# Full attention with one exponential over three PSUM banks instead of two

## The chip, the cores and the metric

The kernel runs on 8 cores of one Trainium2 chip, four on each die. All cores run the same program on their own share of the tokens. The metric is device time in microseconds (us) of the slowest core, as a median over runs. TensorE does the matmuls (its work stands as PE in the profile, its weight loads as PEld), ScalarE (ACT) the exponentials, VectorE (DVE) the rest of the arithmetic near PSUM, GpSimd (POOL) some arithmetic on SBUF and part of the DMA issues, SyncE (SP) the other DMA issues.

## The reference, cut to what matters

An encoder layer is applied to a prompt of 8192 tokens and to four samples of 2048 tokens. Eight heads ("a") use full attention over all keys and 16 meta tokens, with two key/value heads; eight heads ("b") use a window. This is the full attention, the only part that the change touches in substance:

```python
def global_gqa(q, k, v):
    G = N_HEADS_A // N_KV_A                      # 8 query heads, 2 key/value heads
    scale = HEAD_DIM ** -0.5                     # HEAD_DIM = 128
    def attend(qb):
        qg = qb.reshape(B, L, N_KV_A, G, HEAD_DIM)
        s = jnp.einsum('blkgd,bskd->bkgls', qg, k).astype(jnp.float32) * scale
        p = jax.nn.softmax(s, axis=-1).astype(v.dtype)
        o = jnp.einsum('bkgls,bskd->blkgd', p, v)
        return o.reshape(B, L, D_A)
```

Before it stand a norm, an input projection, a per-head norm and a rotary embedding; after it a gate `silu(z)` and the output projection with a residual.

## The kernel before, in words

Each core owns 1024 query tokens of the prompt and 1024 of a sample. `make_plan` writes one list of steps, in order, for the prompt (tag "p") and then for the sample (tag "s"): norms and projections for the window heads, window attention, keys and values of all tokens (`kvphase`), the queries' projection (`aproj`), full attention (`aattn`), and the output projection (`outproj`). Each engine's program walks that one list and issues the instructions that are its own, in that order; each engine works its queue first in, first out, and semaphores (one name each, a count that only grows) hold the engines together. Nothing else sets the order.

Full attention goes head by head (8) and by halves of 512 queries (2), so there are 16 **chunks** for each sequence. In a chunk the keys go by tiles of 128: 64 tiles for the prompt, 16 for the sample, and a last one of 16 meta keys. A **unit** is two tiles (one, of 16 keys, at the end): 33 units in a prompt chunk, 9 in a sample chunk. A unit has three steps. The **scores** (step `as`, L932) are one matmul for each tile, 128 keys x 512 queries into a PSUM bank of its own. The **exponential** (step `aexp`, L681, and L684 for the 16 meta keys) reads the unit's two banks in one instruction of 128x1024 and writes a buffer PT in SBUF in bf16. The **PV matmuls** (step `apv`, L945) are four for each tile (128x129, the 129th column sums the weights), which add into two banks psB over the whole chunk. The pipeline puts the scores of unit n ahead of the PV of unit n-2 in TensorE's queue.

PSUM has 8 banks: psA is six, psB two. In full attention the six are three pairs, taken in turn (`pair`, semaphores `pr0` to `pr2`, which count the exponentials that have read a pair): the scores of unit n wait until exponential n-3 has ended. PT has three buffers of its own, so exponential n also waits for the PV of unit n-3. At a chunk's end VectorE copies psB to a buffer OE (L839), and TensorE's next chunk waits for that copy (`oev`) ahead of its first PV.

During the prompt's attention GpSimd issues 32 casts of weights in HBM (L572), one every 15 units. After the attention the output is transposed (step `tr`) through two of the pairs of psA and is projected; other steps use the pairs and the sixth bank as well, and wait for their semaphores.

Of the kernel before, what the change touches and what calls it, by code (L numbers as in the profile page):

```python
# [7 lines left out]
BF16 = mybir.dt.bfloat16  # L8
ACT = mybir.ActivationFunctionType
# [54 lines left out]
def make_plan():  # L64
    P = Plan()
# [212 lines left out]

    def aattn(seq):
        nk = seq["nk"]  # L280
        units = []
        for h in range(8):
            for qc in range(2):
                for u in range(nk // 2 + 1):
                    units.append({"h": h, "qc": qc, "u": u, "cs": [2 * u, 2 * u + 1] if u < nk // 2 else [nk], "nk": nk, "end": u == nk // 2})

        def score(it):
            it["i"] = P.num("a")
            it["pair"] = P.num("apair") % 3
            P.add("as", it, asc=1)  # L290
            it["asc"] = P.get("asc")
            P.add("aexp", it, **{f"pr{it['pair']}": 1})
            it["exp"] = (f"pr{it['pair']}", P.get(f"pr{it['pair']}"))

        def apv(it):
            P.add("apv", it, pv=1)
            if it["end"]:
                P.add("aoev", {**it, "pv": P.get("pv"), "e": P.num("oe") % 2}, oev=1, rl=1, og=1)

        todo = [g for g in groups[26:34] + groups[34:50] + groups[50:58] if g not in cast_at] if seq["tag"] == "p" else []  # L300
        for n, _ in enumerate(pipe(units, [(0, score), (2, apv)])):
            if todo and n % 15 == 1:
                cast(todo.pop(0))
        for h2 in range(4):
            o = {"src": "OGA", "h2": h2, "pair": P.num("pair") % 2}
            P.add("tr", {**o, "og": P.get("og")}, xtr=1)
            o["xtr"] = P.get("xtr")
            P.add("trev", {**o, "pv_at": P.get("pv")}, **{f"pr{o['pair']}": 1})
# [25 lines left out]
    for seq in SEQS:  # L334
        p = seq["tag"] == "p"
# [13 lines left out]
        n = seq["slots"] + 1  # L349
# [32 lines left out]
def build_program():  # L382
    P = make_plan()
# [21 lines left out]
    with es:  # L405
# [18 lines left out]
        negc = place("negc", [128, 2], F32)  # L424
# [11 lines left out]
        o_og = area(16384)  # L436
        OGA = place("OGA", [128, 8, 1024], BF16, o_og)
        wkv = place("wkv", [128, 16, 512], BF16, o_og)
        o_x = area(24576)
        xf = [place(f"xf{i}", [128, D], F32, o_x + 8192 * i) for i in range(2)]  # L440
        xb = [place(f"xb{i}", [128, D], BF16, o_x + 16384 + 4096 * i) for i in range(2)]
        QTA = place("QTA", [128, 8, 1024], BF16, o_x)
        PT = [place(f"PT{i}", [128, 1024], BF16, o_x + 16384 + 2048 * i) for i in range(3)]
        PTB = [place(f"PTB{i}", [128, 768], BF16, o_x + 16384 + 1536 * i) for i in range(3)]
        o_r = area(66656)
        KAT = place("KAT", [128, 2, 8208], BF16, o_r)
# [23 lines left out]
        psA = es.enter_context(nc.psum_tensor("psA", [128, 6, 512], F32))  # L470
        psB = es.enter_context(nc.psum_tensor("psB", [128, 2, 512], F32))

        names = ["dcast", "dcr", "sh", "wsc", "dqr", "gq", "dc", "dcp", "ini", "iniA", "dwk", "xst", "xb", "xtr", "pr0", "pr1", "pr2", "proj", "ev0", "ev1", "vev", "qst", "qp", "qr",
                 "qt", "ttr", "tcp", "sc", "bex", "pv", "rl", "og", "asc", "oev"]
        names += [f"{n}{i}" for n in ("dxf", "dw", "dbias") for i in range(2)] + [f"{n}{i}" for n in ("drope", "dxr", "dout") for i in range(4)]
        sem = {n: es.enter_context(nc.semaphore(n)) for n in names}
# [145 lines left out]
        def act_program():  # L622
# [5 lines left out]
            for s in P.steps:  # L628
# [38 lines left out]
                elif kind == "bexp":  # L667
                    n = 128 * len(s["kts"])
                    ac.wait_ge(*s["add"])
                    ac.wait_ge("sh", 4)  # L670
                    ac.wait_ge("pv", s["pv_free"])
                    ac.wait_ge("xtr", at("xtr"))
                    ACTE.activation(out=(PTB3 if s["hp"] == 3 else PTB)[s["i"] % 3][:, 0:n], in_=(SB3 if s["hp"] == 3 else SB)[s["i"] % 2][:, 0:n], func=ACT.Exp, bias=negc[:, 1:2]).then_inc(sem["bex"], 1)  # L673
                elif kind == "aexp":
                    p = s["i"] % 3
                    ac.wait_ge("asc", s["asc"])
                    ac.wait_ge("pv", at("pv"))
                    ac.wait_ge("xtr", at("xtr"))
# [170 lines left out]
        def pe_program():  # L849
            pe, PE = Engine(nc.tensor), nc.tensor  # L850
            pe.wait_ge("dcp", 16)
            for s in P.steps:
                at = lambda n: s["at"].get(n, 0)
                kind = s["kind"]
                if kind == "tr":
                    p = s["pair"]
                    pe.wait_ge(f"pr{p}", at(f"pr{p}"))
                    if s["src"] in ("ZGB", "OGA"):
                        pe.wait_ge("og", s["og"])
                    else:  # L860
                        pe.wait_ge("xb", s["x"] + 1)
# [10 lines left out]
                elif kind in ("pj", "kv"):  # L872
                    pu = s["pu"]
                    pe.wait_ge(f"ev{pu}", at(f"ev{pu}"))
                    pe.wait_ge("pr2" if pu == 0 else "oev", at("pr2") if pu == 0 else at("oev"))
                    if kind == "kv":
                        pe.wait_ge("dwk", at("dwk"))
                        pe.wait_ge("wsc", at("wsc"))
# [25 lines left out]
                elif kind == "bs":  # L904
                    p, hl, b, i = s["pair"], s["hl"], s["b"], s["hp"] % 2
                    pe.wait_ge(f"pr{p}", at(f"pr{p}"))
                    pe.wait_ge("tcp", s["tcp"])
                    for n, kt in enumerate(s["kts"]):
                        ins = PE.matmul(pair_f(p)[:, n * 128:(n + 1) * 128], lhsT=KBT[i][:, hl, kt * 128:(kt + 1) * 128],  # L909
# [2 lines left out]
                elif kind == "bpv":  # L912
                    hl, i, pt = s["hl"], s["hp"] % 2, (PTB3 if s["hp"] == 3 else PTB)[s["i"] % 3]
                    pe.wait_ge("bex", s["bex"])
                    pe.wait_ge("og", at("og"))
                    pe.wait_ge("pr2", at("pr2"))
                    pe.wait_ge("ev0", s["z"][0])
                    pe.wait_ge("ev1", s["z"][1])
                    last = len(s["kts"]) - 1
# [1 line left out]
                        ins = PE.matmul(psOB, lhsT=pt[:, n * 128:(n + 1) * 128], rhs=VBE[i][:, kt, hl, 0:129], start=(n == 0), stop=(n == last))  # L921
                    ins.then_inc(sem["pv"], 1)
                elif kind == "as":
                    p, g = s["pair"], s["h"] // 4
                    pe.wait_ge(f"pr{p}", at(f"pr{p}"))
                    if s["i"] % (16 * (s["nk"] // 2 + 1)) < 3 or s["u"] == 0:
                        pe.wait_ge("tcp", at("tcp"))
                        pe.wait_ge("og", at("og") if p == 2 else 0)
                        pe.wait_ge("ev0", at("ev0"))
                    for i, c in enumerate(s["cs"]):  # L930
                        m = 128 if c < s["nk"] else 16
                        ins = PE.matmul(psA[:m, 2 * p + i, :], lhsT=KAT[:, g, c * 128:c * 128 + m], rhs=QTA[:, s["h"], s["qc"] * 512:(s["qc"] + 1) * 512],  # L932
                                        start=True, stop=True)
                    ins.then_inc(sem["asc"], 1)
                elif kind == "apv":
# [128 lines left out]
```

## Time and profile before

| | before |
|---|---|
| median of 2 runs | 2459.05 us (2458.59 to 2459.51) |
| the profiled execution, its own time | 2457.6 us |
| its span, slowest core (core 2) | 2456.6 us |
| spans of the 8 cores | 2447.4 to 2456.6 us |
| PE busy | 2241.8 us (91%) |
| PEld busy | 1647.0 us (67%) |
| ACT busy | 1470.4 us (60%) |
| DVE busy | 1020.9 us (42%) |
| mean granted TensorE clock of the cores | 0.983 to 0.987 |

All rows are those of core 2, the slowest. Busy time is the union of the instructions' times, so that overlapping neighbours are not counted twice: for L681 the mean of one is 1184 ns, and 640 of them are busy for 649.5 us. A row of the timeline merges equal neighbours: its second column reaches from the start of the first to the end of the last. The ends of matmuls are modelled, so their starts are the better guide.

### The profile page before, as it was taken

What the parts mean: (1) busy time and instruction counts of PE and PEld (TensorE: products, weight loads), DVE (VectorE), ACT (ScalarE), POOL (GpSimd) and SP (SyncE); (2) the same over time, 40 slices, a digit from 0 to 9 for tenths busy, and PEclk for the clock granted to TensorE, in tenths of its full rate; (3) what the DMA queues carried; (4) which work ended last, traced back from release to release, by engine and by line L of the source; (5) the groups of instructions that cost most, each with busy time, mean ns of one, the idle gap of its engine ahead of it and who ended that gap; (6) DMA issues with size and microseconds to landing.
All of it is one profiled execution on the core that took longest, in us unless ns stands there. A gap on an engine that the chain in (4) does not pass through costs nothing.

```text
span 2456.6 us, 58570 instructions; the slowest of 8 cores (2447.4 to 2456.6 us)
## 1 busy us (share of the span) xinstructions
PE 2241.8 (91%) x20964; PEld 1647.0 (67%) x20964; DVE 1020.9 (42%) x2265; ACT 1470.4 (60%) x3245; POOL 458.6 (19%) x713
## 2 busy tenths in 40 slices
PE   4799999799998999999999997899998998999999
PEld 3688888555554785555555565788877755775588
DVE  4654555587786710000000013434555466502222
ACT  3453454688886529999999962125345464449900
POOL 0000000167777710000000000000000057600000
PEclk8999999899999999999999999999999999999999
DMA  7563342567675333333343328752212131110066
GB/s 211 132 119 57 64 85 36 185 229 237 241 247 167 57 70 70 70 70 70 70 77 71 61 49 264 215 144 72 72 53 69 56 115 61 60 62 2 2 184 194
DMA packets 77340, 268.40 MB, mean 109 GB/s; under 512 B 8960, under 2 KB 54272, under 8 KB 54400
## 3 DMA queue, kind: packets, MB, share of 16 engines
q0 software_dynamic: 12336, 117.48, 21.9%
q1 hardware_dynamic: 46288, 130.38, 16.5%
q10 hardware_dynamic: 18432, 16.79, 2.0%
q8 instruction: 174, 2.85, 0.5%
q14 instruction: 110, 0.90, 0.1%
HBM read 324.42 MB, written 50.33 MB: 153 GB/s over the span
## 4 chain that ended last, share of the span: by engine, by line
PE 66%; DMA 11%; DVE 8%; issue 7%; ACT 6%; POOL 1%; DVEq 1%; ACTq 0%; SPq 0%; POOLq 0%
PE psB L895 18%; PE psA L895 17%; PE psB L945 14%; PE psA L932 11%; DMA xf<-xall 5%; ACT xb L636 3%; DVE xb L714 2%; DMA xf<-xloc_p 2%; PE psA L870 2%; DMA xres<-xloc_p 1%; DMA ws<-w_grp 1%; PE psA L909 1%; PE psB L902 1%; DMA y<-ysb 1%; DVE OE L839 1%
## 5 line engine op out<-in xcount | busy, mean ns | idle before, releaser
L681 ACT ACTIVATE PT<-psA,negc 128x1024 bf16<-128x1024 f32 x640 | 649.5, 1184 | 6.3 <-PE psA L932 3.9
L945 PEld LDWEIGHTS psB<-VAE,PT 128*128 128x128 bf16 (+1 forms) x5248 | 315.4, 97 | 274.3 <-issue 251.8
L895 PE MATMUL psB<-ws,xnT 128*128 128x256 bf16 x3584 | 435.5, 275 | 2.5 <-DMA ws<-w_grp 2.2
L895 PE MATMUL psA<-ws,xnT 128*128 128x256 bf16 x3584 | 433.7, 275 | 2.6 <-issue 0.5
L945 PE MATMUL psB<-VAE,PT 128*128 128x129 bf16 (+1 forms) x5248 | 406.5, 219 | 19.8 <-DVE OE L839 12.6
L932 PE MATMUL psA<-QTA,KAT 128*128 128x512 bf16 (+1 forms) x1312 | 393.5, 380 | 0.6 <-ACT OGA L666 0.6
L895 PEld LDWEIGHTS psA<-ws,xnT 128*128 128x128 bf16 x3584 | 344.6, 98 | 52.3 <-issue 10.5
L895 PEld LDWEIGHTS psB<-ws,xnT 128*128 128x128 bf16 x3584 | 345.8, 99 | 46.1 <-issue 3.9
L839 DVE COPY OE<-psB 128x516 f32<-128x516 f32 x32 | 22.2, 695 | 705.9 <-PE psB L945 705.9
L653 ACT ACTIVATE junk<-wk 128x128 bf16<-128x128 f32 x612 | 184.0, 301 | 199.6 <-DVE wk L768 190.9
L636 ACT ACTIVATE xb<-xf 128x2048 bf16<-128x2048 f32 x94 | 179.5, 1910 | 163.8 <-PE psA L870 59.4
L673 ACT ACTIVATE PTB<-SB,negc 128x768 bf16<-128x768 f32 (+1 forms) x128 | 117.5, 921 | 220.9 <-DVE SB L822 220.8
L822 DVE TENSOR_TENSOR SB<-psA,BIAS 128x768 f32<-128x768 f32 (+1 forms) x128 | 120.1, 939 | 209.2 <-PE psA L909 209.1
L569 POOL DMA_DIRECT2D ws<-wbf x39 | 21.9, 561 | 739.1 <-PE psB L895 389.6
L870 PE MATMUL psA<-identb,xb 128*128 128x128 bf16 x1504 | 103.6, 224 | 59.5 <-DVE xb L714 58.9
L714 DVE TENSOR_SCALAR xb<-xf,st 128x2048 bf16<-128x2048 f32 x94 | 121.6, 1293 | 75.2 <-ACT st L640 75.2
L895 PE MATMUL psB<-wkv,xnT 128*128 128x512 bf16 x656 | 149.9, 382 | 0.3
L895 PE MATMUL psA<-wkv,xnT 128*128 128x512 bf16 x656 | 149.8, 382 | 0.1
L870 PEld LDWEIGHTS psA<-identb,xb 128*128 128x128 bf16 x1504 | 92.1, 100 | 82.0 <-issue 77.4
L902 PE MATMUL psB<-identb,qt 128*128 128x128 bf16 x612 | 84.1, 219 | 61.4 <-DVE KBT L814 23.0
L606 POOL TENSOR_TENSOR wxg<-wk,gt 128x256 f32<-128x256 f32 x82 | 100.4, 1224 | 152.9 <-ACT wk L645 150.4
L793 DVE SCALAR_TENSOR_TENSOR qt<-wk,wst,gt 128x128 bf16<-128x128 f32 x320 | 97.3, 346 | 43.2 <-ACT wst L657 42.9
(96 smaller groups left out, 2558.7 us busy)
## 6 DMA issues: line engine op xcount, KB each, us to landing
xf<-xall SPq DMA_DIRECT2D x64, 1024.0 KB, 5.3
ws<-wbf POOLq DMA_DIRECT2D x39, 1024.0 KB, 5.1
wbf<-w_grp POOLq DMA_DIRECT2D x32, 1024.0 KB, 7.8
ws<-w_grp POOLq DMA_DIRECT2D x25, 1024.0 KB, 9.0
y<-ysb ACTq DMA_DIRECT2D x128, 128.0 KB, 4.9
xf<-xloc_p SPq DMA_DIRECT2D x14, 1024.0 KB, 6.8
xf<-xloc_s SPq DMA_DIRECT2D x10, 1024.0 KB, 6.5
rope<-rope_p SPq DMA_DIRECT2D x65, 128.0 KB, 5.2
```

What stands on the lines that cost most here:

```text
L606: POOL.tensor_tensor(out=heads(wxg[b][:]), in0=heads(wk[k][:]), in1=gt[:, s["g"], :].unsqueeze(1).broadcast_to([128, 2, 128]), op=ALU.mult ...
L636: ACTE.activation(out=xb[i][:], in_=xf[i][:], func=ACT.Square, accum_out=st[i][:, 0:1]).then_inc(sem["xst"], 1)
L653: ACTE.activation(out=junk[:, hs], in_=wk[k][:, hs], func=ACT.Square, accum_out=w[:, h:h + 1]).then_inc(sem["qst"], 1)
L673: ACTE.activation(out=(PTB3 if s["hp"] == 3 else PTB)[s["i"] % 3][:, 0:n], in_=(SB3 if s["hp"] == 3 else SB)[s["i"] % 2][:, 0:n], func=ACT ...
L681: ACTE.activation(out=PT[p][:].rearrange("p (a n) -> p a n", a=2), in_=psA[:, 2 * pr:2 * pr + 2, :], func=ACT.Exp, bias=negc[:, 0:1]).then ...
L714: DVE.tensor_scalar(out=xb[i][:], in0=xf[i][:], scalar1=st[i][:, 2:3], scalar2=None, op0=ALU.mult).then_inc(sem["xb"], 1)
L822: DVE.tensor_tensor(out=(SB3 if s["hp"] == 3 else SB)[i % 2][:, 0:n], in0=pair_f(s["pair"])[:, 0:n], in1=BIAS[s["hp"] % 2][:, s["cls"], s[ ...
L870: ins = PE.transpose(out=pair_bf(p)[:, c * 128:(c + 1) * 128], in_=blk, identity=identb[:])
L895: ins = PE.matmul(proj_bank(pu)[:, 0:n], lhsT=lhs, rhs=w[:, c, :], start=(c == 0), stop=(c == 15))
L902: ins = PE.transpose(out=psT[:, h * 128:(h + 1) * 128], in_=qt[s["k"] % 2][:, h * 128:(h + 1) * 128], identity=identb[:])
L932: ins = PE.matmul(psA[:m, 2 * p + i, :], lhsT=KAT[:, g, c * 128:c * 128 + m], rhs=QTA[:, s["h"], s["qc"] * 512:(s["qc"] + 1) * 512], start ...
L945: ins = PE.matmul(pso(j), lhsT=pt[:m, i * 512 + j * 128:i * 512 + (j + 1) * 128], rhs=VAE[:m, vpos(s, c), g, 0:129], start=(s["u"] == 0 an ...
```

## The change

A unit is three key tiles. A prompt chunk has 21 units of three tiles and a last one of one whole tile and the 16 meta keys; a sample chunk has 5 of three tiles and such a last one. The six banks of psA are two groups of three (`tri`, semaphores `tx0` and `tx1`), and the exponential reads three banks in one instruction of 128x1536; the last unit of a chunk has two exponentials, of 128x512 and 16x512. The three PT buffers grow from 1024 to 1536 columns. The casts are spread one every 11 units. The waits of other steps on these banks take in the new semaphores, and the scores' waits for what the stages before left in the banks name counts from the start of the attention.

```diff
     def aattn(seq):
         nk = seq["nk"]
+        begin = {"begin": {name: P.get(name) for name in ("tcp", "og", "ev0", "pr0", "pr1")}}
...
-                for u in range(nk // 2 + 1):
-                    units.append({"h": h, "qc": qc, "u": u, "cs": [2 * u, 2 * u + 1] if u < nk // 2 else [nk], "nk": nk, "end": u == nk // 2})
+                for u in range(nk // 3 + 1):
+                    units.append({"h": h, "qc": qc, "u": u, "cs": list(range(3 * u, min(3 * u + 3, nk + 1))), "nk": nk, "end": u == nk // 3, **begin})
 
         def score(it):
             it["i"] = P.num("a")
-            it["pair"] = P.num("apair") % 3
+            it["tri"] = P.num("tri") % 2
             P.add("as", it, asc=1)
             it["asc"] = P.get("asc")
-            P.add("aexp", it, **{f"pr{it['pair']}": 1})
-            it["exp"] = (f"pr{it['pair']}", P.get(f"pr{it['pair']}"))
+            P.add("aexp", it, **{f"tx{it['tri']}": 1})
+            it["exp"] = (f"tx{it['tri']}", P.get(f"tx{it['tri']}"))
...
-            if todo and n % 15 == 1:
+            if todo and n % 11 == 1:
...
-        o_x = area(24576)
+        o_x = area(25600)
...
-        PT = [place(f"PT{i}", [128, 1024], BF16, o_x + 16384 + 2048 * i) for i in range(3)]
+        PT = [place(f"PT{i}", [128, 1536], BF16, o_x + 16384 + 3072 * i) for i in range(3)]
...
-                    pr = s["pair"]
-                    if len(s["cs"]) == 2:
-                        ACTE.activation(out=PT[p][:].rearrange("p (a n) -> p a n", a=2), in_=psA[:, 2 * pr:2 * pr + 2, :], func=ACT.Exp,
-                                        bias=negc[:, 0:1]).then_inc(sem[f"pr{pr}"], 1)
-                    else:
-                        ACTE.activation(out=PT[p][:16, 0:512], in_=psA[:16, 2 * pr, :], func=ACT.Exp,
-                                        bias=negc[:16, 0:1]).then_inc(sem[f"pr{pr}"], 1)
+                    tri, n = s["tri"], len(s["cs"]) - s["end"]
+                    ins = ACTE.activation(out=PT[p][:, 0:512 * n].rearrange("p (a n) -> p a n", a=n), in_=psA[:, 3 * tri:3 * tri + n, :], func=ACT.Exp,
+                                          bias=negc[:, 0:1])
+                    if s["end"]:
+                        ins = ACTE.activation(out=PT[p][:16, 512 * n:512 * n + 512], in_=psA[:16, 3 * tri + n, :], func=ACT.Exp, bias=negc[:16, 0:1])
+                    ins.then_inc(sem[f"tx{tri}"], 1)
...
-                    pe.wait_ge("pr2" if pu == 0 else "oev", at("pr2") if pu == 0 else at("oev"))
+                    pe.wait_ge("tx1" if pu == 0 else "oev", at("tx1") if pu == 0 else at("oev"))
...
-                    p, g = s["pair"], s["h"] // 4
-                    pe.wait_ge(f"pr{p}", at(f"pr{p}"))
-                    if s["i"] % (16 * (s["nk"] // 2 + 1)) < 3 or s["u"] == 0:
-                        pe.wait_ge("tcp", at("tcp"))
-                        pe.wait_ge("og", at("og") if p == 2 else 0)
-                        pe.wait_ge("ev0", at("ev0"))
+                    p, g, begin = s["tri"], s["h"] // 4, s["begin"]
+                    pe.wait_ge(f"tx{p}", at(f"tx{p}"))
+                    pe.wait_ge("tcp", begin["tcp"])
...
-                        ins = PE.matmul(psA[:m, 2 * p + i, :], lhsT=KAT[:, g, c * 128:c * 128 + m], rhs=QTA[:, s["h"], s["qc"] * 512:(s["qc"] + 1) * 512],
+                        ins = PE.matmul(psA[:m, 3 * p + i, :], lhsT=KAT[:, g, c * 128:c * 128 + m], rhs=QTA[:, s["h"], s["qc"] * 512:(s["qc"] + 1) * 512],
```

TensorE's queue at the start of the prompt's attention and in the steady state, before. Scores are `psA<-QTA,KAT`, PV is `psB<-VAE,PT`; a row with waits is the first matmul of its step.

```order
L932 MATMUL psA<-QTA,KAT 128x512 [waits tcp,ev0]
L932 MATMUL psA<-QTA,KAT 128x512 x5
L945 MATMUL psB<-VAE,PT_72 128x129 [waits pr0,ev1]
L945 MATMUL psB<-VAE,PT_72 128x129 x7
L932 MATMUL psA<-QTA,KAT 128x512 x2
L945 MATMUL psB<-VAE,PT_73 128x129 [waits pr1]
L945 MATMUL psB<-VAE,PT_73 128x129 x7
```

The same place with the change (L937 is the scores, L950 PV):

```order
L937 MATMUL psA<-QTA,KAT 128x512 [waits tcp,ev0]
L937 MATMUL psA<-QTA,KAT 128x512 x5
L937 MATMUL psA<-QTA,KAT 128x512 [waits tx0]
L937 MATMUL psA<-QTA,KAT 128x512 x2
L950 MATMUL psB<-VAE,PT_72 128x129 [waits ev1]
L950 MATMUL psB<-VAE,PT_72 128x129 x11
L937 MATMUL psA<-QTA,KAT 128x512 [waits tx1]
L937 MATMUL psA<-QTA,KAT 128x512 x2
L950 MATMUL psB<-VAE,PT_73 128x129 x12
```

The wait for an exponential has moved from the PV matmuls to the scores that stand ahead of them: scores n and PV n-2 now need the same exponential, n-2.

TensorE's queue at the end of the first chunk, before; the 16x512 scores are those of the meta keys, and the wait for `oev` is the next chunk's first PV.

```order
L932 MATMUL psA<-QTA,KAT 16x512
L945 MATMUL psB<-VAE,PT_72 128x129 [waits pr0]
L945 MATMUL psB<-VAE,PT_72 128x129 x7
L932 MATMUL psA<-QTA,KAT 128x512 x2
L945 MATMUL psB<-VAE,PT_73 128x129 [waits pr1]
L945 MATMUL psB<-VAE,PT_73 128x129 x7
L932 MATMUL psA<-QTA,KAT 128x512 x2
L945 MATMUL psB<-VAE,PT_74 128x129 [waits pr2]
L945 MATMUL psB<-VAE,PT_74 128x129 x3
L932 MATMUL psA<-QTA,KAT 128x512 x2
L945 MATMUL psB<-VAE,PT_72 128x129 [waits pr0,oev]
```

The same place with the change:

```order
L937 MATMUL psA<-QTA,KAT 16x512
L950 MATMUL psB<-VAE,PT_73 128x129 x12
L937 MATMUL psA<-QTA,KAT 128x512 [waits tx0]
L937 MATMUL psA<-QTA,KAT 128x512 x2
L950 MATMUL psB<-VAE,PT_74 128x129 x12
L937 MATMUL psA<-QTA,KAT 128x512 [waits tx1]
L937 MATMUL psA<-QTA,KAT 128x512 x2
L950 MATMUL psB<-VAE,PT_72 128x129 x8
L937 MATMUL psA<-QTA,KAT 128x512 [waits tx0]
L937 MATMUL psA<-QTA,KAT 128x512 x2
L950 MATMUL psB<-VAE,PT_73 128x129 [waits oev]
```

The scores of the next chunk's first unit now wait for the last whole exponential of this one, and two units of scores, not three, stand ahead of the wait for `oev`.

ScalarE's queue at the same chunk end, before:

```order
L681 ACTIVATE PT_73<-psA,negc 128x1024 [waits asc,pv]
L684 ACTIVATE PT_74<-psA,negc 16x512 [waits asc,pv]
L681 ACTIVATE PT_72<-psA,negc 128x1024 [waits asc,pv]
```

And with the change:

```order
L681 ACTIVATE PT_74<-psA,negc 128x1536 [waits asc,pv]
L681 ACTIVATE PT_72<-psA,negc 128x512 [waits asc,pv]
L684 ACTIVATE PT_72<-psA,negc 16x512
L681 ACTIVATE PT_73<-psA,negc 128x1536 [waits asc,pv]
```

The last unit of a chunk has one exponential more than before, its last whole tile's.

## Rows read from the trace of the kernel before

**Rows 1.** The page: busy time by slice, in tenths; PEclk is the granted clock.
```profile
PE   4799999799998999999999997899998998999999
ACT  3453454688886529999999962125345464449900
PEclk8999999899999999999999999999999999999999
```
**Rows 2.** Busy time by window: both full attentions; PE, PEld, DVE, ACT, POOL, PEclk, DMA share.
```profile
926.70:1453.90 527.20, 517.88 (x5187) 306.94 (x5188) 30.18 (x90) 523.22 (x529) 15.28 (x32) 1.00 0.34 65
2189.90:2330.90 141.00, 131.65 (x1350) 82.67 (x1350) 30.17 (x90) 138.59 (x145) 0.00 (x0) 1.00 0.02 9
```
**Rows 3.** Timeline of ACT in the prompt's attention: start us, us, instruction, idle before it.
```profile
1190.60 3.12 ACT L681 ACTIVATE PT<-psA,negc 128x1024 bf16<-128x1024 f32 x3
1193.93 29.24 ACT L681 ACTIVATE PT<-psA,negc 128x1024 bf16<-128x1024 f32 x29 [0.20 <-PE psA L932]
1222.83 0.66 ACT L684 ACTIVATE PT<-psA,negc 16x512 bf16<-16x512 f32 x1
1223.50 3.12 ACT L681 ACTIVATE PT<-psA,negc 128x1024 bf16<-128x1024 f32 x3
...
1453.17 0.66 ACT L684 ACTIVATE PT<-psA,negc 16x512 bf16<-16x512 f32 x1
```
**Rows 4.** Timeline of ACT in the sample's attention, its first chunk.
```profile
2189.94 8.14 ACT L681 ACTIVATE PT<-psA,negc 128x1024 bf16<-128x1024 f32 x8
2197.92 0.66 ACT L684 ACTIVATE PT<-psA,negc 16x512 bf16<-16x512 f32 x1
2198.49 3.08 ACT L681 ACTIVATE PT<-psA,negc 128x1024 bf16<-128x1024 f32 x3
```
**Rows 5.** By line: duration ns min/median/max, first and last start us (L681: 928 to 1000).
```profile
L681 ACT ACTIVATE PT<-psA,negc x70: 1105/1178/1332, 927.7 to 999.5; 128x1024 bf16<-128x1024 f32 x70
...
L684 ACT ACTIVATE PT<-psA,negc x32: 662/662/662, 959.5 to 2330.2; 16x512 bf16<-16x512 f32 x32
```
**Rows 6.** Timeline from 1028.95 us: two units of TensorE and the exponential between.
```profile
1028.68 0.59 PE L932 MATMUL psA<-QTA,KAT 128*128 128x512 bf16 x2
...
1029.11 0.62 PE L945 MATMUL psB<-VAE,PT 128*128 128x129 bf16 x8
1029.43 1.11 ACT L681 ACTIVATE PT<-psA,negc 128x1024 bf16<-128x1024 f32 x1 [0.20 <-PE psA L932]
...
1029.57 0.59 PE L932 MATMUL psA<-QTA,KAT 128*128 128x512 bf16 x2
```
**Rows 7.** Timeline from 1031.45 us: the PV matmuls start after an exponential's end.
```profile
1030.44 3.11 ACT L681 ACTIVATE PT<-psA,negc 128x1024 bf16<-128x1024 f32 x3
...
1032.69 0.27 PE L945 MATMUL psB<-VAE,PT 128*128 128x129 bf16 x2
```
**Rows 8.** Timeline, a chunk's end: its last PV, VectorE's copy, the next PV.
```profile
1026.89 0.40 PE L945 MATMUL psB<-VAE,PT 16*128 16x129 bf16 x4
...
1027.39 0.69 DVE L839 COPY OE<-psB 128x516 f32<-128x516 f32 x1 [30.61 <-PE psB L945]
...
1028.23 0.61 PE L945 MATMUL psB<-VAE,PT 128*128 128x129 bf16 x8 [0.41 <-DVE OE L839]
```
**Rows 9.** Timeline at the start of the prompt's attention.
```profile
926.71 5.22 ACT L681 ACTIVATE PT<-psA,negc 128x1024 bf16<-128x1024 f32 x5
...
928.08 0.61 PE L945 MATMUL psB<-VAE,PT 128*128 128x129 bf16 x8 [1.93 <-ACT PT L681]
...
930.46 1.07 PE L945 MATMUL psB<-VAE,PT 128*128 128x129 bf16 x8
...
932.18 0.84 PE L945 MATMUL psB<-VAE,PT 128*128 128x129 bf16 x8
932.54 13.22 ACT L681 ACTIVATE PT<-psA,negc 128x1024 bf16<-128x1024 f32 x13 [0.61 <-PE psA L932]
```
**Rows 10.** Busy time by window at that start, columns as in rows 2.
```profile
929.00:933.00 4.00, 4.00 (x30) 2.85 (x30) 0.00 (x0) 3.39 (x4) 0.00 (x0) 0.57 0.61 131
933.00:937.00 4.00, 4.00 (x46) 2.76 (x44) 0.00 (x0) 4.00 (x5) 0.00 (x0) 1.00 0.02 4
```
**Rows 11.** The page: DMA issues, KB each, median us to landing.
```profile
wbf<-w_grp POOLq DMA_DIRECT2D x32, 1024.0 KB, 7.8
```

More of the change, by code:

```diff
@@ L471, in build_program @@
         psB = es.enter_context(nc.psum_tensor("psB", [128, 2, 512], F32))
-        names = ["dcast", "dcr", "sh", "wsc", "dqr", "gq", "dc", "dcp", "ini", "iniA", "dwk", "xst", "xb", "xtr", "pr0", "pr1", "pr2", "proj", "ev0", "ev1", "vev", "qst", "qp", "qr",
+        names = ["dcast", "dcr", "sh", "wsc", "dqr", "gq", "dc", "dcp", "ini", "iniA", "dwk", "xst", "xb", "xtr", "pr0", "pr1", "tx0", "tx1", "proj", "ev0", "ev1", "vev", "qst", "qp", "qr",
                  "qt", "ttr", "tcp", "sc", "bex", "pv", "rl", "og", "asc", "oev"]
@@ L857, in pe_program @@
                     pe.wait_ge(f"pr{p}", at(f"pr{p}"))
+                    pe.wait_ge("tx0", at("tx0"))
+                    pe.wait_ge("tx1", at("tx1"))
                     if s["src"] in ("ZGB", "OGA"):
@@ L906, in pe_program @@
                     pe.wait_ge(f"pr{p}", at(f"pr{p}"))
+                    pe.wait_ge("tx0", at("tx0"))
+                    pe.wait_ge("tx1", at("tx1"))
                     pe.wait_ge("tcp", s["tcp"])
@@ L915, in pe_program @@
                     pe.wait_ge("og", at("og"))
-                    pe.wait_ge("pr2", at("pr2"))
+                    pe.wait_ge("tx1", at("tx1"))
                     pe.wait_ge("ev0", s["z"][0])
@@ L923, in pe_program @@
                 elif kind == "as":
-                    p, g = s["pair"], s["h"] // 4
-                    pe.wait_ge(f"pr{p}", at(f"pr{p}"))
-                    if s["i"] % (16 * (s["nk"] // 2 + 1)) < 3 or s["u"] == 0:
-                        pe.wait_ge("tcp", at("tcp"))
-                        pe.wait_ge("og", at("og") if p == 2 else 0)
-                        pe.wait_ge("ev0", at("ev0"))
+                    p, g, begin = s["tri"], s["h"] // 4, s["begin"]
+                    pe.wait_ge(f"tx{p}", at(f"tx{p}"))
+                    pe.wait_ge("tcp", begin["tcp"])
+                    pe.wait_ge("og", begin["og"])
+                    pe.wait_ge("ev0", begin["ev0"])
+                    pe.wait_ge("pr0", begin["pr0"])
+                    pe.wait_ge("pr1", begin["pr1"])
                     for i, c in enumerate(s["cs"]):
                         m = 128 if c < s["nk"] else 16
-                        ins = PE.matmul(psA[:m, 2 * p + i, :], lhsT=KAT[:, g, c * 128:c * 128 + m], rhs=QTA[:, s["h"], s["qc"] * 512:(s["qc"] + 1) * 512],
+                        ins = PE.matmul(psA[:m, 3 * p + i, :], lhsT=KAT[:, g, c * 128:c * 128 + m], rhs=QTA[:, s["h"], s["qc"] * 512:(s["qc"] + 1) * 512],
                                         start=True, stop=True)
```

## The prediction

> **What bounds the kernel now.** I read the slices first [rows 1]: PE is near full nearly everywhere, ACT is at 9 only in two stretches. The windows of these two, the full attentions, show ACT busy for 523.2 of 527.2 us (99%) and 138.6 of 141.0 us (98%), TensorE at its full clock of 2.4 GHz (granted 1.00), DMA at 0.34 and 0.02 [rows 2]. PE reads 98% and 93% there as well, so a third view has to tell them apart: the timeline. In the steady state 29 exponentials start one after another in 28.90 us, 0.997 us each, with no gap [rows 3]. TensorE, where it has work waiting, needs 0.89 us for a unit (1028.68 to 1029.57: two scores 0.43, eight PV 0.46) [rows 6]. ScalarE sets the pace and TensorE waits 0.11 us in each unit. What the attention gains, the kernel gains: the stages around it follow one another on TensorE's queue.
>
> A chunk takes (1453.17-959.5)/15 = 32.91 us in the prompt and (2330.2-2197.92)/15 = 8.82 in the sample, from one meta exponential to the next [rows 3 to 5].
>
> **What an exponential costs.** A start-to-start distance is 0.997 us for two banks and 0.57 for one (the meta keys', 2197.92 to 2198.49) [rows 3, 4]. So a bank costs 0.427 and an instruction 0.143 on top. The durations agree: 1105 ns and 662 ns at least, 443 apart [rows 5]. Three banks: 0.143+3x0.427 = **1.424 us**, 0.475 a tile instead of 0.499. No row has three banks: the bounds are 1.50 (1.5 x 0.997, nothing of the fixed share saved) and TensorE's own pace, below. I take 1.424, since one bank against two shows the fixed share plainly. What else may differ is the end: durations grow from 1105 to 1332 ns in a run of exponentials [rows 5] while starts keep their distance, a lag of the end of up to 0.23 us. I count 1.105+0.427 = 1.53 us for one without lag and up to 0.2 of lag late in a chunk.
>
> The instructions removed give a second reading: 33 become 23 in a prompt chunk, 9 become 7 in a sample chunk, 192 in all, by 0.143 = 27.5 us. The Trainium skill (Trace Analysis, "Optimizing Scalar/DVE Operations") puts the access overhead of Scalar on PSUM at about 51 ns; by that the 192 would be worth an estimated 9.8 us; the measured distance of one bank to two speaks against it.
>
> **The two groups.** The scores of unit n now wait for exponential n-2, not n-3, and hold the PV of n-2 behind them in the queue. Handoffs: exponential end to first matmul 0.14 (second exponential of the row ends at 1030.44+3.11-1.00 = 1032.55, PV at 1032.69) [rows 7]; end of scores (1028.68+0.59) to exponential 0.16 [rows 6]. A score matmul takes 0.216 and the last one ends 0.38 after its start (0.59-0.216), so three end 0.81 after the first starts. From the start of exponential n to the earliest start of n+2: 1.53+0.14+0.81+0.16 = 2.64 us, against 2x1.424 = 2.85. **Slack 0.21**, which the lag eats at the end of a prompt chunk: I add 0.06 us for each of those.
>
> TensorE: three scores 0.65 and 12 PV at 0.057, 0.68, make 1.33 in a unit of 1.424; slack 0.10. It is never the bound, but a delay is worked off only at 0.1 us a unit, as before. PT: PV of unit n is done some 1.53+0.14+0.65+0.68+0.3 = 3.3 us after exponential n starts, and exponential n+3 wants its buffer at 4.27; no wait.
>
> **The chunk's end**, with t = 0 at the start of the last three-bank exponential. ACT then has the 128x512 (1.42) and the 16x512 (1.99), and is free at 2.56. The next chunk's first scores need the exponential that began at 0: ready at 1.53+lag+1.11, so 2.84 in the prompt (lag 0.2) and 2.70 in the sample (0.06). ACT stands 0.28 and 0.14 us. Further on: TensorE's first scores at 1.88, then PV, the second unit's scores at 3.21, the chunk's last PV (8 matmuls) 3.86 to 4.48. VectorE's copy to the next PV costs 1028.23-(1026.89+0.40) = 0.94 [rows 8], so that PV starts at 5.42. The third unit's scores go ahead of it (at 4.53, ready 5.50; ACT wants them at 5.69). The fourth unit's follow it at 6.10, ready 7.07; ACT wants them at 7.11. That is 0.04 to spare, where before the wait for the copy cost ACT 0.20 of idle time in each prompt chunk [rows 3]. The first stall replaces the second.
>
> **The sum.** Prompt chunk: 20x1.424+2.84+0.06 = 31.38, so 1.53 less; 15 of them 22.9. The last one has no successor: 32x0.997+0.66 = 32.56 becomes 21x1.424+0.57+0.66+0.06 = 31.19, 1.4 less. Sample: 4x1.424+2.70 = 8.40, 0.42 less, 15 of them 6.3; the last 8.64 becomes 8.35, 0.3 less. Together **30.9 us**.
> To be taken off: the first exponential of each attention waits for three scores instead of two, 2x0.22 = 0.4. Behind the last exponential stand 8 PV instead of 4, 2x0.23 = 0.5. At the prompt's start TensorE stands 1.93 us before the first PV, and from 929 to 933 us its clock is granted at 0.57, that is 4.0x0.43x2 = 3.4 us at 1.2 GHz; a unit there takes 1.72 us (930.46 to 932.18) and the first chunk lost (959.5-926.71)-32x0.997 = 0.9 us [rows 5, 9, 10]. With the change TensorE stands about 0.4 longer, then needs 2.65 for a unit at that clock; in 3.4 us it does 1.3 units where ACT would do 2.4, so 1.5 lost, 0.6 more.
> The rest I cost at nothing. The casts: 32 go in 342 of 352 units, the last issued 10 units (14 us) before the end where it was 62 units before; one lands in 7.8 us [rows 11], still inside; without that cover the next weight load would wait for the rest. The added waits of `tr`, `bs`, `pj` and PV of the window heads are on counts passed long before. The scores' wait on `begin` counts asks for the same events at the start. The moved SBUF areas cost nothing.
> Sum: 30.9-0.4-0.5-0.6 = 29.4 us. The profiled execution goes from 2457.6 to 2428.2; the median of the runs stands 1.45 above it, so the forecast is **2429.6 us**, 1.2% less.
>
> **Rivals.**
> 1. *The loop through two groups binds.* If end lag and handoffs come out more than 0.21 longer, each further 0.1 us costs 0.05 a unit, 448 units (22x16+6x16), 22 us. From 0.34 in all the gain is gone; in between lie 2430 to 2458. For it: the lag of 0.23 in [rows 5], and that exponentials of three banks may lag by half as much again. Against: the lag builds up over some 28 exponentials, and a late start resets it. Chance 0.09.
> 2. *Slower: TensorE's clock falls at the chunks' ends.* There TensorE stands 0.2 ahead of the third scores and 0.2 ahead of the PV behind the copy, and its queue's head now waits in every unit with only two groups behind it. A stretch at 1.2 GHz as in [rows 9, 10] costs 1.5 us. One in each of 32 chunks instead of one in the first: 31x1.5 = 46, so 2476; from 20 stretches on the change is a loss. The Trainium skill (TensorE: Matmul & The Clock Gate, "A second HAM failure mode: psum-queue depth-cycling") tells of a kernel that cycles through PSUM banks, idles briefly between groups of matmuls, and has its clock fall and rise again. Against: TensorE waited 0.11 in each unit and 0.41 at each chunk's end before too [rows 8], and the clock read 1.00 over both attentions [rows 2]; it now stands less. Chance 0.04.
> 3. *The fixed share isn't saved*, because the exponential pays per bank in a way that one and two banks don't show, or most of the 0.143 is no cost of the instruction. By the skill's 51 ns the chunks would give 10 us, 2449; by 1.50 for three banks nothing, 2459. Chance 0.05.
> 4. *More than forecast*: the stalls at the chunk's end and the late starts don't come (0.34 and 0.14 us, 15 times each, 7 us) and the clock stays up at the start: 2421. Chance 0.08.
> That the change doesn't do what it says is excluded by the instruction order: 128x1536 exponentials stand there.
>
> **Numbers.** The forecast has 0.74 and its own range is 2423 to 2437, from stalls of 0 to 0.5 us at 30 chunk ends. To hold 8 in 10 and take in the nearer halves of rivals 1 and 4, the range is 2419 to 2444. A measurement of this kernel can tell about 2% (49 us) from no change. Faster by more needs 2410, below TensorE's slack and every case here but an unseen one: 0.01. Slower by more needs 2508, a clock that falls again and again: 0.01. Within: 0.98.
>
> **What would show it.** Starts of L681 at 1.42 us distance; at 1.50, rival 3. ACT idle of 0.1 to 0.3 us ahead of a chunk's first exponential, put down to the scores; idle in every unit would be rival 1. The copy's wait no longer reaches ACT. PEclk 1.00 in the attentions but for the first 4 us; less, rival 2. Meta exponentials of the prompt 31.4 us apart, of the sample 8.4. The prompt's attention shorter by 24 us, the sample's by 6, all other stages unchanged within 1. A change in the other stages would make the forecast wrong without touching its steps.

## The result and the profile after

The changed kernel takes 2432.23 us in the median of 9 runs; its time is **0.9881 of the kernel before, 95% interval 0.9866 to 0.9896**: 1.2% or some 29 us faster. (Some executions are slow ones, in which the cores of a die run at a lower granted clock, 3 of these 9 and 4 of the 8 of the kernel before, whose median over all is 2480.82; the ratios leave them out, and so does every median from here on: 2459.38 before and 2430.16 after.) The profiled execution took 2431.86 us, 25.7 less than that of before; the mean of the eight cores' spans fell from 2452.5 to 2423.9 us, 28.6 less.

The page after, its slices (columns as in [rows 1]) and two of its groups (line, engine, tile, shapes, count, then busy us and mean ns of one, then idle time ahead):

```profile
PE   4799999799999899999999987799998898999999
...
ACT  3453444588787437999999952125345464449800
PEclk9999999899999999999999999999999999999999
...
L681 ACT ACTIVATE PT<-psA,negc 128x1536 bf16<-128x1536 f32 x448 | 619.5, 1512 | 4.3 <-PE psA L937 2.8
...
L950 PEld LDWEIGHTS psB<-VAE,PT 128*128 128x128 bf16 (+1 forms) x5248 | 330.2, 97 | 122.8 <-issue 29.3
```

ScalarE still fills both attentions; they are only shorter. The window of the prompt's, columns as in [rows 2], has it busy for 500.24 of 503.50 us, with the granted clock at 1.00:

```profile
928.10:1431.60 503.50, 498.00 (x5186) 338.95 (x5186) 30.18 (x90) 500.24 (x369) 15.54 (x32) 1.00 0.36 68
```

Its timeline in the sample's attention and in the prompt's, on core 3, the slowest (start us, us, instruction, idle ahead), shows the new pace:

```profile
2183.60 0.66 ACT L684 ACTIVATE PT<-psA,negc 16x512 bf16<-16x512 f32 x1
2184.24 7.87 ACT L681 ACTIVATE PT<-psA,negc 128x1536 bf16<-128x1536 f32 x6
2192.00 0.66 ACT L684 ACTIVATE PT<-psA,negc 16x512 bf16<-16x512 f32 x1
```
```profile
991.60 0.66 ACT L684 ACTIVATE PT<-psA,negc 16x512 bf16<-16x512 f32 x1
992.29 30.78 ACT L681 ACTIVATE PT<-psA,negc 128x1536 bf16<-128x1536 f32 x22
1022.81 0.66 ACT L684 ACTIVATE PT<-psA,negc 16x512 bf16<-16x512 f32 x1
1023.59 30.85 ACT L681 ACTIVATE PT<-psA,negc 128x1536 bf16<-128x1536 f32 x22
1054.26 0.66 ACT L684 ACTIVATE PT<-psA,negc 16x512 bf16<-16x512 f32 x1
...
1399.34 0.66 ACT L684 ACTIVATE PT<-psA,negc 16x512 bf16<-16x512 f32 x1
1400.39 30.75 ACT L681 ACTIVATE PT<-psA,negc 128x1536 bf16<-128x1536 f32 x22 [0.39 <-PE psA L937]
```

In a prompt chunk 21 three-bank exponentials and the one of 128x512 lie between 992.29 and the meta exponential at 1022.81. Less the 0.57 us of the 128x512, that is 29.95/21 = 1.426 us apiece; without one wait of 0.03 in each chunk it is 1.424. From the meta exponential to the next exponential there are 0.69 and 0.78 us where 0.57 is the distance of a ready one: a wait of 0.12 to 0.21 at the chunk's end (0.48 ahead of the last chunk, 1399.34 to 1400.39), and 0.07 in the sample (2183.60 to 2184.24). Every second prompt chunk is also longer within, mostly by 0.1 to 0.3 us, as the one from 1023.59 to 1054.26 (30.67 us, not 30.52), by one late exponential in its middle whose cause stays open. Most of these waits lie inside rows that the timeline merges, since the lag of the last end covers them. The meta exponentials stand (1430.87-960.0)/15 = 31.39 us apart in the prompt and (2301.18-2175.08)/15 = 8.41 in the sample, where they were 32.91 and 8.82 [rows 3 to 5]:

```profile
L684 ACT ACTIVATE PT<-psA,negc x32: 662/662/663, 960.0 to 2301.2; 16x512 bf16<-16x512 f32 x32
...
L681 ACT ACTIVATE PT<-psA,negc x50: 728/1551/1668, 928.2 to 999.5; 128x1536 bf16<-128x1536 f32 x48, 128x512 bf16<-128x512 f32 x2
```

The second row, of 928 to 1000 us, has the durations in ns (the minimum is a 128x512): those of the 128x1536 end at 1668.

The starts of both attentions have a stretch at the lower clock. The timeline and the windows (PE, PEld, DVE, ACT and POOL busy, PEclk, DMA) of core 3 at the sample's start, and the prompt's window:

```profile
2166.07 4.41 ACT L681 ACTIVATE PT<-psA,negc 128x1536 bf16<-128x1536 f32 x3
2167.75 0.81 PE L937 MATMUL psA<-QTA,KAT 128*128 128x512 bf16 x3 [2.47 <-ACT PT L681]
...
2170.41 1.51 PE L950 MATMUL psB<-VAE,PT 128*128 128x129 bf16 x12
2170.78 1.54 ACT L681 ACTIVATE PT<-psA,negc 128x1536 bf16<-128x1536 f32 x1 [0.30 <-PE psA L937]
...
2173.07 2.12 ACT L681 ACTIVATE PT<-psA,negc 128x1536 bf16<-128x1536 f32 x2 [0.75 <-PE psA L937]
```
```profile
928.00:932.00 4.00, 2.15 (x13) 1.51 (x14) 0.00 (x0) 3.89 (x4) 0.41 (x1) 0.75 0.77 131
932.00:936.00 4.00, 4.00 (x37) 2.61 (x36) 0.00 (x0) 2.97 (x3) 0.00 (x0) 0.82 0.62 131
2168.00:2174.00 6.00, 6.00 (x47) 3.77 (x45) 0.00 (x0) 4.95 (x4) 0.00 (x0) 0.72 0.16 64
```

TensorE stood 2.47 us ahead of the third unit's scores (1.93 ahead of the first PV before [rows 9]), and then 12 PV matmuls span 1.51 us instead of 0.84. From the first exponential to the first meta exponential the sample takes 2175.08-2166.07 = 9.01 us. Before it took 7.98 [rows 4], and the shorter chunk should have taken 5x1.424+0.57 = 7.69: 1.3 us are lost. The stretch is not new. Before, it stood at the prompt's start on 3 cores of 8 and at the sample's on 2 (not on core 2, the one shown); in this profile of the change it stands on 4 and on all 8.

### The profile page after: what moved, and what is told of

It is laid out like the page before. It is cut to its first block, busy times and chain, and to the rows that moved or that the text cites. A ratio compares the mean times of both kernels' runs of the same rounds, so it can differ in the third digit from the quotient of the medians.

```text
span 2430.7 us, 57705 instructions; the slowest of 8 cores (2417.9 to 2430.7 us)
## 1 busy us (share of the span) xinstructions
PE 2218.7 (91%) x20964; PEld 1683.2 (69%) x20964; DVE 1020.5 (42%) x2265; ACT 1443.6 (59%) x3053; POOL 458.7 (19%) x713
## 4 chain that ended last, share of the span: by engine, by line
PE 54%; ACT 17%; DMA 11%; issue 8%; DVE 7%; POOL 1%; DVEq 0%; ACTq 0%; SPq 0%; POOLq 0%
PE psB L897 18%; PE psA L897 17%; ACT PT L681 10%; PE psA L937 7%; PE psB L950 7%; DMA xf<-xall 5%; ACT xb L637 4%; DVE xb L714 2%; DMA y<-ysb 2%; PE psA L872 2%; DMA xf<-xloc_p 2%; PE psB L904 1%; DMA ws<-w_grp 1%; PE psA L913 1%; PE psA L925 1%
## 5 line engine op out<-in xcount | busy, mean ns | idle before, releaser
L681 ACT ACTIVATE PT<-psA,negc 128x1536 bf16<-128x1536 f32 x448 | 619.5, 1512 | 4.3 <-PE psA L937 2.8
L950 PEld LDWEIGHTS psB<-VAE,PT 128*128 128x128 bf16 (+1 forms) x5248 | 330.2, 97 | 122.8 <-issue 29.3
L950 PE MATMUL psB<-VAE,PT 128*128 128x129 bf16 (+1 forms) x5248 | 375.3, 220 | 6.0 <-DVE OE L839 5.6
L937 PE MATMUL psA<-QTA,KAT 128*128 128x512 bf16 (+1 forms) x1312 | 360.4, 380 | 6.5 <-ACT PT L681 5.2
L937 PEld LDWEIGHTS psA<-QTA,KAT 128*128 128x128 bf16 (+1 forms) x1312 | 102.1, 96 | 95.6 <-issue 17.5
```

Of the source, the lines that this page charges most:

```text
L681: ins = ACTE.activation(out=PT[p][:, 0:512 * n].rearrange("p (a n) -> p a n", a=n), in_=psA[:, 3 * tri:3 * tri + n, :], func=ACT.Exp, bias ...
L937: ins = PE.matmul(psA[:m, 3 * p + i, :], lhsT=KAT[:, g, c * 128:c * 128 + m], rhs=QTA[:, s["h"], s["qc"] * 512:(s["qc"] + 1) * 512], start ...
L950: ins = PE.matmul(pso(j), lhsT=pt[:m, i * 512 + j * 128:i * 512 + (j + 1) * 128], rhs=VAE[:m, vpos(s, c), g, 0:129], start=(s["u"] == 0 an ...
```

## The experiments

Each stands beside runs of the kernel before on its own chip. Unless said otherwise "the change" means the changed kernel.

**The change again.** 

> The change itself again, as the yardstick beside the others on the same chip: 0.988 of the kernel before, prompt chunks 31.3 to 31.5 us apart, sample chunks 8.40.

Measured: 0.9876 (0.9855 to 0.9896). On another chip, beside the last two kernels below:

> The change once more, as the yardstick on this chip for the two beside it: 0.988 of the kernel before within 0.002.

Measured: 0.9887 (0.9871 to 0.9903). The three sets of runs agree within their intervals.

**Is it the instruction?** The same units, groups and waits, the exponential in two pieces:

```diff
-                    ins = ACTE.activation(out=PT[p][:, 0:512 * n].rearrange("p (a n) -> p a n", a=n), in_=psA[:, 3 * tri:3 * tri + n, :], func=ACT.Exp,
-                                          bias=negc[:, 0:1])
+                    for lo, hi in ((0, min(n, 2)), (2, n)):
+                        if hi > lo:
+                            ins = ACTE.activation(out=PT[p][:, 512 * lo:512 * hi].rearrange("p (a n) -> p a n", a=hi - lo), in_=psA[:, 3 * tri + lo:3 * tri + hi, :], func=ACT.Exp,
+                                                  bias=negc[:, 0:1])
```

> The change with the same units, groups and waits, but each three-bank exponential in two instructions, 128x1024 and 128x512. If the instruction's fixed share is what the change saves: 0.997+0.57 = 1.567 us a unit, prompt chunk 34.2, sample chunk 9.1, 56 us slower than the change, 1.01 of the kernel before. Rival, the gain came from where the waits stand or from the larger units on TensorE: still 0.99.

Measured: 1.0135 (1.0117 to 1.0153), 2497.22 us; against the change's 0.988 that is some 62 us more. ScalarE's timeline of this kernel's slowest core; a merged row holds both shapes, under the first one's name, and L686 is its meta exponential:

```profile
1000.68 0.66 ACT L686 ACTIVATE PT<-psA,negc 16x512 bf16<-16x512 f32 x1
1001.66 33.94 ACT L683 ACTIVATE PT<-psA,negc 128x1024 bf16<-128x1024 f32 x43 [0.31 <-PE psA L939]
1035.15 0.66 ACT L686 ACTIVATE PT<-psA,negc 16x512 bf16<-16x512 f32 x1
```

21 units and the 128x512 fill 33.49 us, so a unit is (33.49-0.57)/21 = 1.568 as expected. The wait ahead of the next chunk came out larger, 1001.66-1000.68-0.57 = 0.41 us where the expected chunk of 34.2 leaves 0.15, and the chunk is 34.47. The kernel has 896 exponentials, 224 more than the kernel before; by 0.143 us that is 32 us, and it is some 33 us slower than before by the ratio. So the number of instructions accounts for the time on both sides, and larger units and moved waits alone bring nothing. With the distance of 1.424 us in the change itself, this settles rival 3.

**What do two groups cost?** The kernel before, its units of two tiles, in two pairs of banks:

```diff
-            it["pair"] = P.num("apair") % 3
+            it["pair"] = P.num("apair") % 2
```

> The kernel before with units of two tiles, but only two pairs of banks in turn instead of three: the price of two groups alone. Loop: 1.105+0.14+0.60+0.16 = 2.00 us for two units of 0.997, no slack, so starts 0.997 to 1.01 apart; at a chunk's end the next exponential waits for the last whole one (2.0 against 1.57 us, 0.43 of waiting) and 0.1 behind VectorE's copy. Prompt chunk about 33.05 to 33.4 (32.91 before), sample chunk 9.1 (8.82): 5 to 15 us slower than before. Rival, the group handoff costs nothing: same as before. Rival, it is the main cost: over 20 us slower.

Measured: 1.0059 (1.0043 to 1.0075), 15 us slower than before. Its ScalarE in the prompt and in the sample:

```profile
1030.04 0.66 ACT L684 ACTIVATE PT<-psA,negc 16x512 bf16<-16x512 f32 x1
1031.04 23.52 ACT L681 ACTIVATE PT<-psA,negc 128x1024 bf16<-128x1024 f32 x23 [0.34 <-PE psA L932]
1054.72 9.16 ACT L681 ACTIVATE PT<-psA,negc 128x1024 bf16<-128x1024 f32 x9 [0.16 <-issue]
1063.77 0.66 ACT L684 ACTIVATE PT<-psA,negc 16x512 bf16<-16x512 f32 x1
```
```profile
2246.96 0.66 ACT L684 ACTIVATE PT<-psA,negc 16x512 bf16<-16x512 f32 x1
2247.96 8.34 ACT L681 ACTIVATE PT<-psA,negc 128x1024 bf16<-128x1024 f32 x8 [0.33 <-PE psA L932]
2256.19 0.66 ACT L684 ACTIVATE PT<-psA,negc 16x512 bf16<-16x512 f32 x1
```

Chunks of 33.73 here (1063.77-1030.04) and 9.23. The prompt chunk shown is one of the longer ones: by VectorE's copies they are 33.43 apart in the mean. Both are at or a little above the upper end of what was expected, and so are the 15 us. The next chunk's first exponential comes 1.00 us after the meta one, not 0.57: the 0.43 of the reckoning to the hundredth. These 15 us are the price of two groups with units of two tiles, which leave the loop no slack. They are no term of the change, whose units are longer and whose waits at the chunk's end are 0.12 to 0.21 and 0.07 us.

**Is the chunk's end set by the two groups?** The end unit in one exponential, the meta bank with all its rows (those beyond 16 hold old scores, are not used):

```diff
-                    tri, n = s["tri"], len(s["cs"]) - s["end"]
+                    tri, n = s["tri"], len(s["cs"])
...
-                    if s["end"]:
-                        ins = ACTE.activation(out=PT[p][:16, 512 * n:512 * n + 512], in_=psA[:16, 3 * tri + n, :], func=ACT.Exp, bias=negc[:16, 0:1])
```

> The last unit of a chunk in one exponential of 128x1024 (0.997 us) instead of 128x512 and 16x512 (2 x 0.57 us); the rows of the meta bank beyond the 16 keys are read stale and never used. If the two groups set the chunk's end (the next chunk's first scores wait for the last three-bank exponential: 1.53+lag+1.11 = 2.65 to 2.8 us after its start), the 0.14 us saved turns into 0.14 more of waiting ahead of the next chunk: chunks stay at 31.3 to 31.4 and 8.40, time within 1 us of the change. Rival, only the number of instructions counts: 32 x 0.143 = 4.6 us faster.

Measured: 0.9864 (0.9841 to 0.9888) beside 0.9876 for the change on that chip, medians 2428.1 and 2430.9: not told apart, and too coarse to exclude 4.6 us. The traces do exclude it. VectorE's copies of psB, one at each chunk's end, give the chunk without any other trace of ScalarE; two neighbours of the change, then two of this kernel:

```profile
2194.47 0.70 DVE L839 COPY OE<-psB 128x516 f32<-128x516 f32 x1 [6.11 <-PE psB L950]
2202.87 0.69 DVE L839 COPY OE<-psB 128x516 f32<-128x516 f32 x1 [6.11 <-PE psB L950]
```
```profile
2194.65 0.70 DVE L837 COPY OE<-psB 128x516 f32<-128x516 f32 x1 [6.10 <-PE psB L948]
2203.04 0.70 DVE L837 COPY OE<-psB 128x516 f32<-128x516 f32 x1 [6.10 <-PE psB L948]
```

8.40 and 8.39 us. In the prompt the copies stand 31.3 us apart in both. ScalarE did 0.14 us less in each chunk and stood 0.14 us longer: the first scores of a chunk wait for the last whole exponential of the one before, whatever comes between.

**Is the lower clock at the start TensorE's stand?** Nine more score matmuls in the second unit of each attention, which write its own scores again (`p` is its group):

```diff
+                    if s["qc"] == 0 and s["h"] == 0 and s["u"] == 1:
+                        for i in range(9):
+                            c = s["cs"][i % 3]
+                            ins = PE.matmul(psA[:, 3 * p + i % 3, :], lhsT=KAT[:, g, c * 128:(c + 1) * 128], rhs=QTA[:, s["h"], s["qc"] * 512:(s["qc"] + 1) * 512],
+                                            start=True, stop=True)
                     ins.then_inc(sem["asc"], 1)
```

> Nine more score matmuls (1.9 us) that write the second unit's scores again, at the start of each full attention, where TensorE otherwise stands over 2 us before the first exponential ends. If that stand is what the stretch at 1.2 GHz follows from, the stretch goes: first prompt chunk 31.3 instead of up to 32.6, first sample chunk 8.4 instead of 9.6, 1.2 to 2.5 us faster than the change. Rival, the clock falls there whatever TensorE did: same stretches, and the second exponential perhaps 0.1 us later.

Measured: 0.9861 (0.9839 to 0.9884) beside 0.9876. The slowest core at the sample's start (timeline; then the window):

```profile
2165.13 2.10 PE L942 MATMUL psA<-QTA,KAT 128*128 128x512 bf16 x9
2166.07 7.85 ACT L681 ACTIVATE PT<-psA,negc 128x1536 bf16<-128x1536 f32 x6
2167.76 0.81 PE L937 MATMUL psA<-QTA,KAT 128*128 128x512 bf16 x3 [0.53 <-ACT PT L681]
...
2173.78 0.66 ACT L684 ACTIVATE PT<-psA,negc 16x512 bf16<-16x512 f32 x1
```
```profile
2164.00:2174.00 10.00, 9.18 (x75) 5.39 (x76) 0.00 (x0) 9.59 (x9) 0.53 (x1) 1.00 0.28 105
```

TensorE stands 0.53 us instead of 2.47, the clock stays at 1.00, and from the first exponential to the meta one it takes 7.71 us, not 9.01. The intervals of the two ratios overlap (medians 2427.1 and 2430.9), so it was run again:

> The nine extra score matmuls at each attention's start again. The first sample chunk is 1.2 us shorter on every core and the first prompt chunk 1.2 us shorter on those cores that had the stretch at 1.2 GHz: 1.2 to 2.5 us below the change. Rival, chance from run to run is larger than that: no order between the two.

Measured: 0.9877 (0.9857 to 0.9898) beside 0.9887 of the change on that chip, medians 2430.4 and 2434.1: the same order, the intervals overlap again. In the time of the slowest core the gain is within what changes from one run to the next. The mean of the eight cores' spans is steadier, and shows it: it fell from 2422.3 to 2420.4 us in the first pair and from 2425.6 to 2423.0 in the second, and in each pair the longest execution with the filled start lies below the shortest without. In the three profiles of the change (24 cores) the stretch stands at 14 of 24 starts of the prompt's attention and 23 of 24 of the sample's; in the three with the filled start, the one below included, at none of 48. What the nine matmuls take away is the stand, and they add work; the two can't be told apart here.

**How much room has TensorE?** One and four more matmuls of 128 columns in each unit:

```diff
+                    for _ in range(1):        # 4 in the second kernel
+                        c = s["cs"][0]
+                        ins = PE.matmul(psA[:, 3 * p, 0:128], lhsT=KAT[:, g, c * 128:(c + 1) * 128], rhs=QTA[:, s["h"], s["qc"] * 512:s["qc"] * 512 + 128],
+                                        start=True, stop=True)
                     ins.then_inc(sem["asc"], 1)
```

> One more score matmul of 128 columns (0.055 us, writes the same values again) in each unit. TensorE then needs 1.38 us of the 1.424 and the loop through two groups 2.70 of 2.85: 0 to 2 us slower than the change, chunk distance unchanged. Rival, TensorE is the real bound: 448 x 0.055 = 25 us slower.

> Four more score matmuls of 128 columns in each unit (0.228 us): TensorE needs 1.556 us for a unit and passes ScalarE's 1.424. Prompt chunk 21 x 1.556 + 1.11 + 0.4 = 34.2, sample chunk 9.3: some 60 us slower than the change, and ScalarE stands 0.13 us ahead of each exponential. Rival, TensorE has much more room than the 0.10 us that its rows show: less than 20 us slower.

Measured with four: 2495.28 us in the one execution of four that the rule given with the result leaves in (so there is no ratio), 63 more than the change's profiled one. Copies of its VectorE, a prompt chunk apart:

```profile
1032.83 0.69 DVE L839 COPY OE<-psB 128x516 f32<-128x516 f32 x1 [31.93 <-PE psB L954]
1067.09 0.69 DVE L839 COPY OE<-psB 128x516 f32<-128x516 f32 x1 [31.98 <-PE psB L954]
```

34.26 us; 34.2 was expected (9.40 in the sample, 9.3 expected). Measured with one: 0.9922 (0.9893 to 0.9951) beside 0.9876, 12 us more in the medians. **That expectation missed.** ScalarE in its sample chunks:

```profile
2212.82 0.66 ACT L684 ACTIVATE PT<-psA,negc 16x512 bf16<-16x512 f32 x1
2213.53 7.98 ACT L681 ACTIVATE PT<-psA,negc 128x1536 bf16<-128x1536 f32 x6
2221.39 0.66 ACT L684 ACTIVATE PT<-psA,negc 16x512 bf16<-16x512 f32 x1
```

And TensorE in the chunk before, from the PV behind VectorE's copy on (L941 is the extra matmul):

```profile
2207.69 0.84 PE L954 MATMUL psB<-VAE,PT 128*128 128x129 bf16 x12
...
2208.37 0.81 PE L937 MATMUL psA<-QTA,KAT 128*128 128x512 bf16 x3
...
2209.07 0.84 PE L954 MATMUL psB<-VAE,PT 128*128 128x129 bf16 x12
...
2209.75 0.81 PE L937 MATMUL psA<-QTA,KAT 128*128 128x512 bf16 x3
```

A chunk of 8.57 here where the change has 8.40; the six exponentials take 7.86 from the first start to the meta one's (7.76 in the change, 2184.24 to 2192.00), and 0.07 more lies ahead of them. The steady state has the room (1.38 of 1.424 us), but the place behind VectorE's copy had none: the prediction's own reckoning left 0.04 us there. In this trace the fourth exponential of a sample chunk, the first whose scores follow that PV, starts 1.57 us after the third (2207.82 and 2209.39), in the change 1.45: 0.12 of the 0.17. Behind the copy TensorE then goes from unit to unit in 1.38 us (2208.37 to 2209.75), with no pause for an exponential before the end of the sample chunk; it catches up 0.04 a unit, which a short chunk has not enough units for. In the prompt the chunks are some 0.2 longer. In the mean of the eight cores the two attentions are 6.1 us longer than the change's beside it. The rest lies in stages that the edit doesn't touch, and such a difference is no effect of an edit: the stretch ahead of the prompt's attention, the same in all versions of the change, took from 922.4 to 925.6 us in the mean of the cores of the profiled executions.

**Both edits together**, the merged end unit and the filled start:

> Both edits: the end unit in one exponential and the filled start. If the chunk's end is set by the two groups, merging adds 0 to 0.5 us to what the filled start gives: 1.5 to 3 us below the change, 0.986 to 0.987 of the kernel before. Rival, the merge is worth 4.6 us of its own: 6 to 7 us below the change.

Measured: 0.9856 (0.9833 to 0.9878), median 2427.3 us, beside 0.9887 (2434.1) for the change. It is the lowest ratio of all, a little below the 0.986 to 0.987 expected, and the 6.8 us between the medians is what the rival gave. The traces don't bear the rival out: in the mean of the cores its two attentions take 636.4 us together, 638.5 in the change beside it and 636.4 and 637.1 with the filled start alone. That is 2.1 us for both edits, within the 1.5 to 3 expected, and 0 to 0.7 for the merge; the rest of the 6.8 lies outside the attentions. The intervals overlap, so in the time of the slowest core a gain over the change is likely and not shown.

## Why the prediction was right or wrong

**The bound, and the price of an exponential: right.** ScalarE sets the pace; three banks cost 1.424 us as reckoned from one and two. The split kernel shows that this is the source of the gain. The time fell by 29 us, where 192 instructions by 0.143 give 27.5. The Trainium skill (Perfetto Trace Analysis, "Optimizing Scalar/DVE Operations") has about 51 ns as the access overhead of Scalar on PSUM, by which the 192 would be worth an estimated 10 us. The trace does not agree: for the distance of these instructions its 0.143 us is the figure.

**The two groups: right in kind.** The slack in the steady state held, and rival 1 did not come. The chunk's end is where they cost, and the merged end shows why.

**The chunk's end: right in place, the sizes off a little, and the sum partly by luck.** 0.28 us ahead of the next chunk was forecast in the prompt and 0.12 to 0.21 measured, 0.14 in the sample and 0.07 measured. The lag had been put at 0.2: the durations in a chunk run from 1.53 to 1.67 us, a lag of 0.14. In turn the fourth unit, for which 0.04 to spare was reckoned, comes 0.03 late. The chunks, 31.38 and 8.40 forecast, are 31.39 and 8.41 apart. For the prompt that match is luck: a chunk with the waits that were reckoned alone takes 31.30 (992.29 to 1023.59), and the late exponentials in every second chunk and the 0.48 ahead of the last one, which the prediction doesn't have, make up the rest. It also read the idle time that the profile prints, 0.20, as the wait for the copy before; the starts give 1193.93-1190.60-3x0.997 = 0.34 [rows 3], the rest being hidden by the lag of the end. The sum goes by whole chunks and is not touched by that.

**The starts: one term was missed.** The stretch at 1.2 GHz was priced for the prompt alone, since [rows 4], those of core 2, show none in the sample; on 2 cores of 8 it stood there before as well. With the change TensorE stands 0.5 us longer, and the stretch came at 23 of 24 of the sample's starts: 1.3 us not in the sum. At the prompt's start 1.5 us were reckoned lost, and the first chunk of core 3 lost 960.00-928.16-(21x1.424+0.57) = 1.4. Filling the stand took the stretch away.

**Rival 2, the falling clock, did not come** beyond the starts: PEclk reads 1.00 over the prompt's attention. TensorE's pauses in it are of 0.1 to 0.3 us; what the fall at the starts followed was one stand of 2.5. The Trainium skill (TensorE: Matmul & The Clock Gate, "A second HAM failure mode: psum-queue depth-cycling") has a kernel whose clock falls and rises again as it idles briefly between groups of matmuls; this trace, at 1.00 over 503.5 us, shows no such fall.

**The time:** forecast 2429.6, measured 2432.23 over all executions and 2430.2 over those that the ratio counts; by the ratio 0.9881 x 2459.05 = 2429.8. The remaining difference of the profiled executions (25.7 against 29.4 us) is 1.3 for the sample's start and, for the rest, stages outside: the slowest core is another one, and the cores' means fell by 28.6. That the forecast came within 1 us is finer than the parts of the sum bear.

**The step that failed is the one on what can be told from no change.** The prediction put that at about 2%, 49 us, without a reason from its rows, and so gave 0.98 to "within" and 0.01 to "faster". The runs showed in its place an interval of 0.15% to either side of the ratio, 4 us. A gain of 29 us is many times that, and two further sets of runs repeated it. The sum and the range spoke for a faster kernel (the whole range lay below the time before); the chances said no change. They should have followed the sum: by its own cases, 0.9 or more for faster.

## What to carry to other kernels

Where one engine issues the same instruction back to back, take the distance of starts at two sizes: it splits into a fixed share and a rate, and the third size can be priced before it is built. Count then what the larger piece takes away: fewer buffers in turn cost nothing in the steady state as long as release, refill and start fit into the pieces in between, and show at the seams, where a short piece or a copy breaks the rhythm. State the chances on the bound at which repeated runs differ, not on a round percentage.

## What the runs showed of the hardware

- ScalarE's exponentials from PSUM, back to back: 0.57, 0.997 and 1.424 us from start to start for one, two and three banks. Their ends lag more with each of a run: the duration of the 128x1024 grew from 1.106 to 1.307 us over 24 of them, that of the 128x1536 from 1.533 to 1.668 over 16, some 8.4 ns an instruction in both; after a wait it starts again.
- Work added to TensorE in each unit within its average slack (0.055 of 0.10 us) still lengthened the sample chunk by 0.17 us, half of the 0.33 added to its six units.
- A stand of TensorE of 2.5 us at the start of an attention was followed by a stretch at 1.2 GHz at 37 of 48 starts (three profiles of the change), one of 1.9 to 2.0 us at 5 of 16 (the kernel before), one of 0.5 us at none of 48.
